# x and the weights of k, q0 and v in one row per k tile, and the halo steps of an attention kernel in another order

### What does this kernel compute?

```python
qkv = x @ w_qkv + b_qkv
q, k, v = jnp.split(qkv, [H * HD, (H + KVH) * HD], axis=-1)
...
logits = scores - slopes * dist.astype(jnp.float32)
logits = jnp.where(valid, logits, -jnp.inf)
m = jnp.maximum(jnp.max(logits, axis=-1, keepdims=True), sink)
pexp = jnp.exp(logits - m)
denom = jnp.sum(pexp, axis=-1, keepdims=True) + jnp.exp(sink - m)
out = jnp.einsum('bkgnqs,bnskd->bnqkgd', pexp / denom, vb).reshape(B, S, H * HD)
return out @ w_o
...
x = layer_norm(ALPHA * x + mix, ln1_g[i], ln1_b[i])
ple = (p[i] @ ple_w[i]) * jax.nn.sigmoid(x @ ple_gate_w[i] + ple_gate_b[i])
ffn = conv_ffn(x, ffn_w_up[i], ffn_conv_w[i], ffn_conv_b[i], ffn_w_down[i])
x = layer_norm(ALPHA * x + ffn + ple, ln2_g[i], ln2_b[i])
```

### What does the change do?

x and the weights of k, q0 and v of one k tile stand in one row of 784 floats (14 zeros, 386 of x, 384 of weights) and come in one transfer per k tile, straight into a buffer of their own. `first_units` runs the high x high products as soon as the high parts are there, then high x low, then low x high, and the warm-up has 9 products in place of 16. The six raw buffers are free for the q weights from the start; q2's low part is made on VectorE, and high parts of q, o are made one unit earlier. The transposes of v stand behind the next projections; around the last pair the halo scores stand behind the pair's own scores, and the halo's other steps later.

```diff
-X_PARTS = [(0, 1), (1, 2), (2, 4), (4, 6), (6, 7), (7, 8)]
+NX = 400
+NPRE = NX + len(FIRST) * P
-WARM_START, WARM_LN1 = 16, 5
+WARM_START, WARM_LN1 = 9, 5
...
-    return (kind == "d" and 1 <= i < NF - LATE) or (kind in ("o", "g") and i % 2 == 1) or (kind, i) == ("ug", 0)
+    return (kind == "d" and 1 <= i < NF - LATE) or (kind in ("o", "g") and i % 2 == 1) or (kind, i) in (("q", 2), ("ug", 0))
...
-        B_K, B_H, B_HS = B_PT[0], 0, (0, 6)
+        B_K, B_H, B_HS = B_PT[0], 0, (0, B_PT[1])
...
-                if RAW <= u < RAW + EARLY:
-                    sp.wait_ge(early_lo, 2 * (u - RAW + 1))
-                elif u >= RAW:
+                if u == RAW + EARLY - 1:
+                    sp.wait_ge(early_lo, 2 * EARLY)
+                elif u >= RAW + EARLY:
                     sp.wait_ge(*low_done(u - RAW))
...
-            for i in range(2):
-                load_x(*X_PARTS[i])
-                load_early(0, i, i + 1)
+            for k in range(KT):
+                sp.dma_start(pre[:, k, :], first_in[k]).then_inc(pre_in[k], 16)
+            for i in range(2):
+                half = early_part(EARLY - 1, i)
+                sp.dma_start(raw[EARLY - 1][:, half], weights["q"](1)[:, half]).then_inc(half_in[i], 16)
...
-            for t in (1, 2):
-                load_x(*X_PARTS[t + 1])
-                load_early(t, 0, 2)
-            load_early(3, 0, 2)
-            load_x(*X_PARTS[4])
-            load_x(*X_PARTS[5])
-            for i in range(2):
-                load_early(4, i, i + 1)
+            load(EARLY)
...
 def first_units():
                 for k in range(KT):
-                    w = split[k // 2]
-                    pe.wait_ge(early_lo, k + 1)
-                    pe.wait_ge(x_lo, k + 1)
-                    for n, o in enumerate(outs):
-                        m = (k % 2 * len(outs) + n) * P
-                        last = mm3(o, [w[i][:, m:m + P] for i in range(2)], [xs[i][:, k, NK - o.shape[-1]:NK] for i in range(2)],
-                                   k == 0, k == KT - 1)
+                    pe.wait_ge(x_hi, k + 1)
+                    pe.wait_ge(early_hi, k + 1)
+                    if k < KT - 1:
+                        for n in range(len(outs)):
+                            product(k, n, 0, 0, start=k == 0)
+                        pe.wait_ge(x_lo, k + 1)
+                        for n in range(len(outs)):
+                            product(k, n, 0, 1)
+                        pe.wait_ge(early_lo, k + 1)
+                        for n in range(len(outs)):
+                            last = product(k, n, 1, 0)
...
             for j in range(PAIRS - 1):
                 scores(j)
-                if j == 0:
-                    turn_v()
                 project_q(j + 1, KT // 2, KT)
...
+                else:
+                    turn_v()
                 turn_prob(j)
 
-            halo_scores()
             scores(PAIRS - 1)
             embed(0, 1, 0)
+            halo_scores()
             weigh_v(PAIRS - 2)
             turn_rden(PAIRS - 2)
             turn_prob(PAIRS - 1)
+            embed(0, 1, 1)
             halo_turn_prob()
-            embed(0, 1, 1)
+            weigh_v(PAIRS - 1)
             halo_weigh_v()
-            weigh_v(PAIRS - 1)
+            turn_rden(PAIRS - 1)
             halo_turn_o()
-            turn_rden(PAIRS - 1)
...
# ScalarE
             q_high(0)
+            high("q", 2)
             sc.wait_ge(*used("e", KT // 2 - 1))
             sc.activation(v_tmp[:, :], bank[B_V][:, 0:NK], ACT.Identity, bias=cols[:, C_BV:C_BV + 1]).then_inc(v_sum, 1)
-            high("q", 2)
...
+            high("q", 3)
...
-                if j + 3 < PAIRS:
-                    high("q", j + 3)
+                if j + 4 < PAIRS:
+                    high("q", j + 4)
...
# VectorE
             low_early(EARLY - 1, 1)
+            low("q", 2)
...
+                logits(j)
                 if j == PAIRS - 1:
                     ve.wait_ge(h_qk, 1)
...
-                logits(j)
```

More of the change, by code:

```diff
@@ L50 @@
 EARLY = KT // 2 + 1
-X_PARTS = [(0, 1), (1, 2), (2, 4), (4, 6), (6, 7), (7, 8)]
+NX = 400
+NPRE = NX + len(FIRST) * P
+ALIGN = 16
 RAW = 6
 SPLIT = 6
-WARM_START, WARM_LN1 = 16, 5
+WARM_START, WARM_LN1 = 9, 5
 ACTS = LATE
@@ L86, in low_on_vector, with build @@
     kind, i = ORDER[u]
-    return (kind == "d" and 1 <= i < NF - LATE) or (kind in ("o", "g") and i % 2 == 1) or (kind, i) == ("ug", 0)
+    return (kind == "d" and 1 <= i < NF - LATE) or (kind in ("o", "g") and i % 2 == 1) or (kind, i) in (("q", 2), ("ug", 0))
 def lows_before(u, vector):
     return sum(low_on_vector(i) == vector for i in range(EARLY, u))
-def build(nc, xT, pT_in, w_first, w_q, w_o, w_ple, w_gate, w_up, w_down, columns, tables, halo_tables, sinks,
+def build(nc, first_in, pT_in, w_q, w_o, w_ple, w_gate, w_up, w_down, columns, tables, halo_tables, sinks,
           ln1_g, ln1_b, gate_b, ln2_g, ln2_b, out):
-    weights = {"e": lambda i: w_first[i], "q": lambda i: w_q[i - 1], "p": lambda i: w_ple[i],
+    weights = {"q": lambda i: w_q[i - 1], "p": lambda i: w_ple[i],
                "o": lambda i: w_o[i], "g": lambda i: w_gate[i], "ug": lambda i: w_up[2 * i],
@@ L129, in build @@
         split = [[new(f"w{i}{part}", [P, 1024], F32R) for part in ("h", "l")] for i in range(SPLIT)]
-        x_raw = new("x_raw", [P, KT, NK])
+        pre_all = new("pre", [P, KT * NPRE + ALIGN])
+        pre = pre_all[:, 0:KT * NPRE].rearrange("p (k n) -> p k n", k=KT)
+        x_raw, w_pre = pre[:, :, NX - NK:NX], pre[:, :, NX:NPRE]
         xh, xl, x1h, x1l = share([("xh", [P, KT, NK], F32R), ("xl", [P, KT, NK], F32R)],
@@ L145, in build @@
         ks = [new(f"k{part}", [P, NK], F32R) for part in ("h", "l")]
-        v_tmp = new("v_tmp", [P, NK])
+        v_tmp, rdenT = share([("v_tmp", [P, NK], F32)], [("rdenT", [P, TOK], F32)])
         v = new("v", [P, TB + 1, P])
@@ L159, in build @@
         rden, rden_b = new("rden", [P, 2, TB, KV]), new("rden_b", [P, 2, TB, KV, HD])
-        rdenT = new("rdenT", [P, TOK])
         hprob, hprobT, hprobT_first = new("hprob", [P, KV, HK]), new("hprobT", [P, KV, HR]), new("hprobT_first", [P, KV, HR])
@@ L178, in build @@
         raw_in = [sem(f"raw_in{i}") for i in range(RAW)]
-        early_in = [[sem(f"early_in{u}{i}") for i in range(2)] for u in range(EARLY)]
         early_hi, early_lo, early_ps = sem("early_hi"), sem("early_lo"), sem("early_ps")
         scale_in, conv_in = sem("scale_in"), sem("conv_in")
-        x_in = [sem(f"x_in{i}") for i in range(KT)]
+        half_in = [sem(f"half_in{i}") for i in range(2)]
+        pre_in = [sem(f"pre_in{k}") for k in range(KT)]
         cols_in, table_in, sinks_in, hal_in, p_in = (sem("cols_in"), sem("table_in"), sem("sinks_in"), sem("hal_in"),
@@ L243, in early_part, with early_raw @@
         def early_part(u, i):
-            width = len(FIRST) * P if ORDER[u][0] == "e" else HALF
+            width = len(FIRST) * P if u < EARLY - 1 else HALF
             return slice(i * width, (i + 1) * width)
+        def early_raw(u, i):
+            return w_pre[:, 2 * u + i, :] if u < EARLY - 1 else raw[u % RAW][:, early_part(u, i)]
         def used(kind, i):
@@ L268, in load @@
                 kind, i = ORDER[u]
-                if RAW <= u < RAW + EARLY:
-                    sp.wait_ge(early_lo, 2 * (u - RAW + 1))
-                elif u >= RAW:
+                if u == RAW + EARLY - 1:
+                    sp.wait_ge(early_lo, 2 * EARLY)
+                elif u >= RAW + EARLY:
                     sp.wait_ge(*low_done(u - RAW))
                 sp.dma_start(raw[u % RAW][:, :], weights[kind](i)).then_inc(raw_in[u % RAW], 16)
[L275 to L281, removed]
+            for k in range(KT):
+                sp.dma_start(pre[:, k, :], first_in[k]).then_inc(pre_in[k], 16)
             for i in range(2):
-                load_x(*X_PARTS[i])
-                load_early(0, i, i + 1)
+                half = early_part(EARLY - 1, i)
+                sp.dma_start(raw[EARLY - 1][:, half], weights["q"](1)[:, half]).then_inc(half_in[i], 16)
             sp.dma_start(cols[:, C_G1:C_END], columns[:, C_G1:C_END]).then_inc(cols_in, 16)
             sp.dma_start(table[:, T_QS:T_END], tables[:, T_QS:T_END]).then_inc(scale_in, 16)
-            for t in (1, 2):
-                load_x(*X_PARTS[t + 1])
-                load_early(t, 0, 2)
-            load_early(3, 0, 2)
-            load_x(*X_PARTS[4])
-            load_x(*X_PARTS[5])
-            for i in range(2):
-                load_early(4, i, i + 1)
+            load(EARLY)
             sp.dma_start(sink_b[:, :, :].rearrange("p a j -> p (a j)"), sinks[0, :].partition_broadcast(P)).then_inc(sinks_in, 16)
             sp.dma_start(hal[0:HR, :], halo_tables[:, :]).then_inc(hal_in, 16)
-            load(EARLY)
             sp.dma_start(table[:, 0:T_QS], tables[:, 0:T_QS]).then_inc(table_in, 16)
@@ L341, in first_units, with product @@
```

(94 more changed lines are left out.)

### Where does the old version spend its time?

The page is one execution under the profiler, slowest core; times in us unless marked ns, Lnnn a source line. Parts: engine busy times, 40 slices in busy tenths (PEclk is TensorE's granted clock), DMA queues, the critical chain, the costliest instruction groups (busy, mean ns, idle before and its releaser), DMA issues.

```text
span 327.6 us, 5932 instructions; the slowest of 8 cores (324.8 to 327.6 us)
## 1 busy us (share of the span) xinstructions
PE 314.9 (96%) x2245; PEld 288.3 (88%) x2245; DVE 214.9 (66%) x398; ACT 182.0 (56%) x344; POOL 191.9 (59%) x100
## 2 busy tenths in 40 slices
PE   8699999999999999999999999999999999999991
PEld 8698888867999788999999999999999999999981
DVE  2546666765996655457665597688679668644465
ACT  4447887788530733895555555555555555556400
POOL 1005535413963341999997777776666666698800
PEclk9789999999999999999999999999999999999998
DMA  7996931212839068656666555555555555582003
GB/s 176 288 328 188 270 120 64 72 58 68 255 131 283 37 123 327 190 173 180 207 181 196 199 182 173 192 174 175 189 178 184 195 192 195 192 249 74 0 2 128
DMA packets 17196, 55.57 MB, mean 170 GB/s; under 512 B 2304, under 2 KB 3472, under 8 KB 17168
## 3 DMA queue, kind: packets, MB, share of 16 engines
q1 hardware_dynamic: 17168, 55.19, 52.9%
HBM read 54.13 MB, written 1.05 MB: 168 GB/s over the span
## 4 chain that ended last, share of the span: by engine, by line
PE 87%; ACT 4%; DVE 3%; DMA 2%; issue 1%; POOL 1%; SPq 1%; DVEq 1%; ACTq 0%
PE bank L324 27%; PE bank L325 26%; PE bank L326 26%; DMA raw<-w_first 2%; PE bank L381 2%; PE bank L403 2%; PE bank L419 2%; ACT prob L695 1%; POOL w5l L1190 1%; PE bank L538 1%; PE bank L502 1%; PE bank L427 1%; PE bank L519 1%; DVE prob L898 1%; DVEq L866 0%
## 5 line engine op out<-in xcount | busy, mean ns | idle before, releaser
L838 ACT ACTIVATE tap<-bank,cols 128x256 f32<-128x256 f32 x44 | 25.0, 568 | 67.2 <-PE bank L326 67.2
L1190 POOL TENSOR_TENSOR w5l<-raw,w5h 128x1024 fp32r<-128x1024 f32 x13 | 38.3, 2947 | 27.0 <-ACT w5h L674 26.9
L1125 DVE SCALAR_TENSOR_TENSOR tap<-bank,cols,tap 128x256 f32<-128x256 f32 x44 | 21.2, 483 | 43.9 <-ACT tap L838 43.4
L1190 POOL TENSOR_TENSOR w1l<-raw,w1h 128x1024 fp32r<-128x1024 f32 x13 | 33.2, 2556 | 25.5 <-ACT w1h L674 25.5
L1190 POOL TENSOR_TENSOR w4l<-raw,w4h 128x1024 fp32r<-128x1024 f32 x13 | 33.2, 2556 | 17.4 <-ACT w4h L674 17.3
L1190 POOL TENSOR_TENSOR w2l<-raw,w2h 128x1024 fp32r<-128x1024 f32 x14 | 41.0, 2929 | 4.1 <-ACT w2h L674 4.1
L326 PE MATMUL bank<-x1h,w5l 128*128 128x258 f32 x88 | 25.0, 284 | 0.0
L872 DVE TENSOR_TENSOR w0l<-raw,w0h 128x1024 fp32r<-128x1024 f32 x10 | 24.9, 2489 | 0.0
L324 PE MATMUL bank<-x1h,w5h 128*128 128x258 f32 x88 | 24.9, 282 | 0.0
L325 PE MATMUL bank<-x1l,w5h 128*128 128x258 f32 x88 | 24.8, 282 | 0.0
L1127 DVE SCALAR_TENSOR_TENSOR bank<-bank,cols,tap 128x256 f32<-128x256 f32 x44 | 21.7, 493 | 3.3
(11 more groups left out here) (337 smaller groups left out, 1093.7 us busy)
## 6 DMA issues: line engine op xcount, KB each, us to landing
raw<-w_up SPq DMA_DIRECT2D x44, 512.0 KB, 5.0
raw<-w_down SPq DMA_DIRECT2D x22, 512.0 KB, 4.4
raw<-w_o SPq DMA_DIRECT2D x8, 512.0 KB, 3.3
raw<-w_gate SPq DMA_DIRECT2D x8, 512.0 KB, 5.3
raw<-w_q SPq DMA_DIRECT2D x6, 512.0 KB, 9.9
raw<-w_first SPq DMA_DIRECT2D x3, 384.0 KB, 8.8
raw<-w_ple SPq DMA_DIRECT2D x2, 512.0 KB, 5.0
g_b<-ln_g SPq DMA_DIRECT2D x2, 512.0 KB, 7.5
```

The source lines that it names most:

```text
L838: sc.activation(tap[a][:, :], up_bank(kind, f)[:, HALO:NQ], ACT.Identity, scale=cols[:, c + 2:c + 3], bias=cols[:, c + 3:c + 4]).then_inc( ...
L1125: ve.scalar_tensor_tensor(tap[a][:, :], src[:, 1:1 + TOK], cols[:, c + 1:c + 2], tap[a][:, :], ALU.mult, ALU.add)
L1190: gp.tensor_tensor(w[1][:, :], raw[u % RAW][:, :], f32(w[0][:, :]), ALU.subtract).then_inc(w_lo_gp, 1)
```

### How fast was the old version?

| | before |
|---|---|
| median of 3 runs | 330.1 us (328.55 to 342.8) |
| profiled execution | 329.38 us |
| its span, slowest core | 327.6 us |
| TensorE busy | 314.9 us (96%) |
| VectorE, ScalarE, GpSimd busy | 214.9, 182.0, 191.9 us |
| TensorE on the chain that ended last | 87% |

### What did the forecast say?

The prediction took TensorE to bound the kernel nearly everywhere, and transfers to bound its start. It summed 330.1 - 6.5 + 1.5 + 1.0 - 0.5 = 325.6 and said 325.5 us, range 322 to 329.5 us.

### Faster or slower?

Change in run time: -0.85%.

| | before | after |
|---|---|---|
| median time | 329.4 us (4 runs, 328.55 to 342.8) | 326.06 us (4 runs, 325.76 to 326.39) |
| ratio, 95% interval | | 0.9915 [0.9893, 0.9937] |
| spans of the eight cores in the profiled run | 324.8 to 327.6 us | 322.4 to 324.0 us |

The change makes the kernel 0.85% faster, about 2.8 us.

A forecast was written before the change was run, and what follows sets the result against it.

The forecast's parts named there:

- the mechanism: At the start: most of the forecast gain was put in the order with one transfer per k tile.
- The start: First projections: tiles arriving about every 1.4 us, the last near 14.4, end near 17.5 us; 6.5 us gained at best.
- The clock at the start: First projections: fewer warm-up products and short early stops cost half a clock episode, 1.5 us.
- The rival of 334 us: First unit: shorter warm-up leaves half clock throughout, 11.4 us more, about 334 us; no chance of its own given.
- q2's low part on VectorE: Ahead of the first logits: this low part now stands on VectorE there, costing 1 us.
- The new order around the last pair of heads: Around the last pair TensorE stands 1.1 us in 8, 0.4 on halo exponentials; new order may save 0.5 us.

### Why was the prediction right, and which of its steps were not?

The main cause of the gain is the order in which the start's data lands. With one transfer per k tile, x and weights together, the third tile can be multiplied at 9.4 us and not at 12.4, TensorE no longer stands 3.2 us, and the half clock that followed on four of the eight cores is gone: on the slowest core the last of the first products starts at 18.9 us, not 23.5; in the median of the eight cores at 18.9, not 21.6. With the long rows kept but tiles 3 to 8 sent two by two, the kernel took 0.9983 of the time before in place of 0.9915, the stop at 8 to 12 us was back, and the start lost 1.3 of its 2.7 us in the median and 3.0 of 4.5 at the latest core. Of the rest, the new order of the products is 0.5 us (measured with the old order put back); x and weights in one transfer were not tried apart from it: the same rows sent as two transfers each ended 0.1 us later.

The forecast was 325.5 us, the measured time 326.06, and the mechanism was the named one. That the two are so close is in part luck. The forecast set out from 330.1 us, where the kernel before took 328.4 to 328.9 in the median beside the altered kernels, and it took off 4.6 us, where the ratio gives 2.8. None of its four terms came out at its size, and their errors offset each other.

- **The start, forecast 6.5 us at best; it was 4.6.** The forecast had tiles every 1.4 us and the last at 14.4 us. That came from the bytes moved in the windows, as if all of them were tiles and the rate of 8 to 16 us held from the first tile on. By the windows of the changed kernel 3.8 MB had landed by 16 us (4 us each at 158, 214, 291 and 286 GB/s), and the eight tiles are 3.2 MB of it; the rest is other data, mostly weights and tables for later, issued from 4.9 us on. The tiles were split every 1.7 us in the mean (3.99 to 15.83 us), behind the last one lie the splits and nine products, and the last product starts at 18.9 us, where the forecast had the end at 17.5. This is the term that was mis-sized by the most microseconds on the gain's side: it took the first gap away and did not ask when the last tile would land. The third tile was complete 2.9 us sooner (8.31 us, not 11.19), but the last was split only 1.5 us sooner (15.83, not 17.34).
- **The clock at the start, forecast to cost 1.5 us; it cost none that shows.** On cores 3 and 7 of the changed kernel three products do take 1.06 us up to about 9.5 us, where they take 0.63 at full clock. But these cores end the stretch at 18.99 and 19.08 us, where the others end at 18.6 to 19.0: TensorE on them is busy without a stop from 8 to 20 us and catches up, while on the others it stands up to 1.1 us at a time for tiles that have yet to come. The rival of 334 us, half clock all through the first unit, did not come true, as on no core it lasted past about 10 us. Giving the 16 warm-up products back moved the end by under 0.2 us in the median.
- **q2's low part on VectorE, forecast to cost 1.0 us; the stretch got shorter.** VectorE made it in 1.23 us, where GpSimd had taken 2.39 before, and TensorE had waited 0.3 us for that. With the order around the last pair put back, the stretch from the first projections to the output projection was 54.18 us on most cores, 54.8 before the change: 0.6 us gained, 0.3 of it this wait and 0.3 a stop ahead of the output projection that is gone too. The forecast gave no row for its 1 us.
- **The new order around the last pair of heads, forecast to save 0.5 us; it lost about 1.3.** This is the step with the wrong sign. The forecast counted the 0.4 us of standing that the new order would fill, and not where the rest would go. The wait for the halo's values moved to the very end: TensorE stands 0.60 and then 0.48 us just ahead of the output projection, and on five of eight cores the clock falls to half there (0.61 in the window 74 to 78 us). In the profiled run the cores with the fall have spans of 323.4 to 324.0 us, those without 322.4 to 322.9. With the old order put back the kernel took 324.81 us, 0.9872 of before; with the new order kept and four products on constants in the stops, also 324.81 us (0.9884).

The Trainium skill (TensorE: Matmul & The Clock Gate, Part 1) says that the throttled state is the default and that activity releases it. The kernel with products on constants in the two short stops agrees: they kept the granted clock at 1.00 where it had been 0.61, and the kernel got faster by adding work.

### What carries over to other kernels?

At a start that waits for transfers, cut the data so that each unit of work has all its parts in one transfer of its own, and look at the arrival of the last one: it bounds the gain, not the first gap. When an order around a stage boundary is changed, don't count only the stops that it fills; see where the remaining waits gather, as here 0.60 and 0.48 us of standing just ahead of a dense stage cost 1.3 us of clock. Judge the start with eight cores and not one: before the change the core that ended the first projections last (23.53 us, the earliest 20.37) was the one that set the time.

### What was not expected of the hardware?

- A late transfer now reaches further. The split of q3's weights stands on ScalarE ahead of the first exponentials. It waited 0.47 to 1.31 us on the eight cores of the changed kernel, and the stretch up to the output projection was 54.38 to 54.65 us, longest on the core that waited longest; on one core each of two other kernels (two transfers per tile, 16 warm-up products) it waited 2.71 and 3.21 us. Then TensorE stood 1.17 and 1.47 us, the clock fell to 0.57 at 28 to 32 us, and the output projection began at 76.8 us, about 3 us later than on the other cores. It is one 512 KB transfer that landed late; why it did on just these cores is open. It was not issued late: with two transfers per tile, a core that issued it at 14.53 us waited 1.37 us, the one that issued it at 14.63 us waited 2.71.
- The granted clock in the windows reads 1.00 on core 7 of the changed kernel from 4 to 12 us, though its products up to about 9.5 us take as long as at half clock. At the very start of a run the products' own durations tell more than that column.
- Whether the clock falls behind the same two stops differs from core to core: with equal stops (0.48 us just ahead) it fell on five cores of the changed kernel, on four with 16 warm-up products, and on one with the products in the old order. What decides it was not tried.
